# Order of ScalarE's work in a head loop, and which engine makes the low parts of some weights

**Profiler page.** One profiled execution on the slowest core, in us unless ns is written; L12 is line 12 of the kernel. 1 busy time (PEld: TensorE's weight loads), 2 busy tenths in 40 slices (PEclk: granted clock), 3 DMA queues, 4 the chain that ended last, 5 costly groups with the idle time before them and its releaser, 6 DMA issues.

```text
span 2204.2 us, 33173 instructions
## 1 busy us (share of the span) xinstructions
PE 2141.0 (97%) x12373; PEld 1838.1 (83%) x12373; DVE 1561.5 (71%) x2768; ACT 1296.2 (59%) x2162; POOL 91.7 (4%) x52
## 2 busy tenths in 40 slices
PE   8999999999999989999999998999999999999998
PEld 7888988888888966888788897878887888978887
DVE  6777877767677476767776766577666776868676
ACT  6665766556555266655665566446555655566554
POOL 0001000000002220000000001100001000000001
PEclk9999999999999999999999989999999999999999
DMA  6454345544553432455455331135544554435552
GB/s 266 181 197 152 135 163 201 200 178 174 194 196 139 171 123 77 175 198 202 151 201 180 151 134 39 58 128 207 200 153 177 201 189 156 154 121 190 197 191 86
DMA packets 64954, 362.97 MB, mean 165 GB/s; under 512 B 7512, under 2 KB 8280, under 8 KB 32792
## 3 DMA queue, kind: packets, MB, share of 16 engines
q1 hardware_dynamic: 64368, 360.31, 45.1%
q0 software_dynamic: 128, 0.26, 0.1%
q10 hardware_dynamic: 296, 0.27, 0.0%
HBM read 359.77 MB, written 1.05 MB: 164 GB/s over the span
## 4 chain that ended last, share of the span: by engine, by line
PE 82%; DVE 10%; ACT 5%; issue 1%; DMA 0%; POOL 0%; DVEq 0%; ACTq 0%; SPq 0%; POOLq 0%
PE ps L202 80%; DVE WL L120 4%; ACT work L192 2%; PE ps L207 2%; DVE work L120 2%; ACT WH L192 2%; ACT XBt L192 1%; DVE XBt L131 1%; DVE work L131 1%; DVE small L120 1%; DVE small L131 1%; DVE work L157 0%; DVE work L125 0%; ACT L192 0%; DMA ring<-wts 0%
## 5 line engine op out<-in xcount | busy, mean ns | idle before, releaser
L202 PE MATMUL ps<-XBt,WH 128*128 128x512 f32 (+1 forms) x4208 | 1215.2, 355 | 18.2 <-DVE WL L120 6.8
L120 DVE TENSOR_TENSOR WL<-ring,WH 128x1024 fp32r<-128x1024 f32 x636 | 786.6, 1237 | 370.9 <-ACT WH L192 326.8
L192 ACT ACTIVATE WH<-ring 128x1024 fp32r<-128x1024 f32 (+1 forms) x662 | 701.3, 1059 | 358.8 <-PE ps L202 295.7
L202 PE MATMUL ps<-XBt,WL 128*128 128x256 f32 x3384 | 897.0, 280 | 0.0
L202 PEld LDWEIGHTS ps<-XBt,WH 128*128 128x128 f32 x4208 | 730.9, 190 | 127.0 <-DVE XBt L131 13.6
L202 PEld LDWEIGHTS ps<-XBt,WL 128*128 128x128 f32 x3384 | 642.8, 190 | 26.2
L202 PE MATMUL ps<-WH,HHt 128*128 128x512 f32 x712 | 280.0, 393 | 1.0 <-DVE WL L120 0.7
L202 PE MATMUL ps<-WL,HHt 128*128 128x512 f32 x712 | 277.7, 390 | 0.0
L202 PE MATMUL ps<-WH,HLt 128*128 128x512 f32 x712 | 275.2, 390 | 0.0
L192 ACT ACTIVATE work<-ps 128x256 f32<-128x256 f32 (+5 forms) x454 | 184.5, 414 | 71.5 <-PE ps L202 39.8
L192 ACT ACTIVATE work<-work 128x256 f32<-128x256 f32 (+6 forms) x222 | 98.8, 445 | 177.9 <-DVE work L120 174.2
(11 more groups left out here) (134 smaller groups left out, 1204.4 us busy)
## 6 DMA issues: line engine op xcount, KB each, us to landing
ring<-wts SPq DMA_DIRECT2D x248, 1024.0 KB, 5.8
ring<-wts SPq DMA_DIRECT2D x179, 512.0 KB, 3.8
ring<-wts SPq DMA_DIRECT2D x1, 1152.0 KB, 4.9
ct<-cons SPq DMA_DIRECT2D x1, 1086.5 KB, 5.8
Xt<-x SPq DMA_DIRECT2D x4, 256.0 KB, 5.4
out<-Xt SPq DMA_DIRECT2D x4, 256.0 KB, 2.0
work<-wts SPq DMA_DIRECT2D x1, 512.0 KB, 5.6
ring<-wts SPq DMA_DIRECT2D x1, 288.0 KB, 6.3
```

The lines of the kernel that those rows point to most:

```text
L120: self.done(self.e and self.e.tensor_tensor(out, a, b, op), inc)
L192: self.done(self.e and self.e.activation(out, a, f, **kw), inc)
L202: inst = self.e and self.e.matmul(out, l, r, start=start, stop=stop)
```

**Starting point.**

| What | Value |
|---|---|
| median of 3 runs | 2202.64 us (2202.43 to 2203.32) |
| the profiled execution: its time | 2206.02 us |
| the profiled execution: its span | 2204.2 us |
| TensorE matmul busy | 2141.0 us (97%) |
| VectorE busy | 1561.5 us (71%) |
| ScalarE busy | 1296.2 us (59%) |
| GpSimd busy | 91.7 us (4%), 52 instructions |
| chain that ended last | TensorE 82%, VectorE 10%, ScalarE 5% |

**Reference program.**

```
p_slc = masked_softmax(ss, sel_mask)
o_slc = jnp.einsum('bgrqk,bgqkd->bqgrd', p_slc.astype(v_sel.dtype), v_sel)
...
p_win = masked_softmax(sw, win_mask)
o_win = jnp.einsum('bgrqk,bkgd->bqgrd', p_win.astype(v_win.dtype), v_win)
out = gb[..., 0:1] * o_cmp + gb[..., 1:2] * o_slc + gb[..., 2:3] * o_win
...
return out @ w_out
```

**Modification.** ScalarE's program is reordered within a step: the copy of turned half e of step n-2 is issued in front of the two exponentials of half e of step n, and no longer both copies behind all four exponentials. In `BUSY` six tiles of this mixer are added, `nsa_v` and `nsa_w`, so their low parts are made by VectorE alone; GpSimd loses those six instructions and its list is shortened to the ones left.

```diff
         BUSY = ("ab_q.0", ...
-                "ab_w1.0", "ab_w0.1", "ab_w1.1", "ev_gk.1", ...
+                "ab_w1.0", "ab_w0.1", "ab_w1.1", "nsa_v.0", "nsa_v.1", "nsa_w0.0", "nsa_w1.0", "nsa_w0.1", "nsa_w1.1", "ev_gk.1", ...
...
                 for n in range(NP + 3):
                     if n < NP:
                         c = st[:, n % 3, :]
-                        for e in range(2):
+                    m = n - 2
+                    for e in range(2):
+                        if 0 <= m < NP:
+                            A.wait_ge(f"nsa.t{m}{e}")
+                            if m >= 2:
+                                A.wait_ge(f"nsa.o{m - 2}")
+                            A.act(PT[:, m % 2, e, :], ps[f"nsa.t{m}{e}"][:, 0:384], ACT.Copy, inc=f"nsa.pt{m}{e}", back=2)
+                        if n < NP:
                             s = SM[:, n % 3, e, :]
                             A.wait_ge(f"nsa.mx{n}{e}")
                             for i in range(2):
                                 k, o = 2 * e + i, slice(128 * i, 128 + 256 * i)
                                 A.act(s[:, o], s[:, o], ACT.Exp, scale=-1.0, bias=c[:, k:k + 1], accum_out=c[:, 4 + k:5 + k],
                                       inc=f"nsa.ex{n}" if e and i else None, back=2)
-                    m = n - 2
-                    for e in range(2) if 0 <= m < NP else ():
-                        A.wait_ge(f"nsa.t{m}{e}")
-                        if m >= 2:
-                            A.wait_ge(f"nsa.o{m - 2}")
-                        A.act(PT[:, m % 2, e, :], ps[f"nsa.t{m}{e}"][:, 0:384], ACT.Copy, inc=f"nsa.pt{m}{e}", back=2)
                     m = n - 3
                     if m >= 0 and m % 2:
                         A.wait_ge(f"nsa.o{m}")
...
-                for piece in ("nsa_c0.0", "nsa_c0.1", "nsa_c1.0", "nsa_c1.1", "nsa_q0.0", "nsa_q0.1", "nsa_q1.0", "nsa_q1.1",
-                              "nsa_k0.0", "nsa_k1.0", "nsa_v.0", "nsa_v.1", "nsa_w0.0", "nsa_w1.0"):
+                for piece in ("nsa_c0.0", "nsa_c0.1", "nsa_c1.0", "nsa_c1.1", "nsa_q0.0", "nsa_q0.1", "nsa_q1.0", "nsa_q1.1"):
                     lo(G, ahead(piece))
```

More of the change, by code:

```diff
@@ L311, in build @@
         BUSY = ("ab_q.0", "ab_q.1", "ab_k.0", "ab_k.1", "ab_v.0", "ab_v.1", "ab_g.0", "ab_g.1", "ab_o.0", "ab_o.1", "ab_w0.0",
-                "ab_w1.0", "ab_w0.1", "ab_w1.1", "ev_gk.1", "ev_gq.0", "ev_gq.1", "ev_gv.0", "ev_gv.1", "ev_z.0", "ev_z.1", "ev_w0.0", "ev_w1.0", "ev_w0.1",
+                "ab_w1.0", "ab_w0.1", "ab_w1.1", "nsa_v.0", "nsa_v.1", "nsa_w0.0", "nsa_w1.0", "nsa_w0.1", "nsa_w1.1", "ev_gk.1", "ev_gq.0", "ev_gq.1", "ev_gv.0", "ev_gv.1", "ev_z.0", "ev_z.1", "ev_w0.0", "ev_w1.0", "ev_w0.1",
                 "ev_w1.1", "od_ix.1", "od_kv.0", "od_kv.1", "od_q0.0", "od_q0.1", "od_q1.0", "od_q1.1", "od_w0.0", "od_w1.0", "od_w0.1", "od_w1.1")
```

**Outcome.** The kernel needs nearly the same time, 0.23% less.

Over 16 runs each, the kernel before took 2204.16 us (median; 2202.43 to 2207.44) and the changed one 2198.95 us (2197.21 to 2204.7). The ratio is 0.9977 with a 95% interval of 0.9971 to 0.9984: about 5.1 us less, between 3.5 and 6.4 us. The profiled execution of the changed kernel took 2197.22 us, its span is 2195.4 us. That is 8.8 us less than the span before, so this pair of traces flatters the change.

A forecast was written before the change was run, and what follows sets the result against it. TensorE was taken to bound the kernel, with slack in the early head steps. Reorder 1.0, low parts 1.6 and clock 0.6 us summed to 3.2 us, so 2199.4 us, with 8 chances in 10 for 2195.8 to 2202.4 us.

The forecast's parts named there:

- The likeliest case: Whole kernel: time within 0.2% of before, chance 0.64, against 0.30 for faster and 0.06 for slower by over 0.2%.
- TensorE has slack only early, from 820 us on there is little to gain: Early head steps, 790 to 820 us: TensorE busy 15.31 of 20 us, gain expected; afterwards 19.08 of 20, little gain.
- The reorder gives 1.0 us in the early steps: Early head steps: turned halves reach TensorE about 0.9 us earlier, the next turn's wait swallowing most; 1.0 us in all.
- Two moved low parts save 0.8 us each: Where VectorE and GpSimd ran together: two of six moved pieces counted on the path, 0.80 us each, 1.6 us.
- The clock gives 0.6 us: Early steps: less idling may keep TensorE's clock; 0.91 over 20 us loses 1.8 us, 0.6 of it counted.
- The way to a slower kernel: Head steps: exponentials 0.84 us later delay reciprocal and next turn; half of that in 14 steps, 5.9 us; slower 0.06.

**Why the prediction was right, and where it was not.**

The main cause of the measured 5.1 us, with 2.1 to 2.3 us of them, is a joint effect of both halves of the change at the end of the head loop. The earlier copies alone gave a ratio of 0.9995 (0.9986 to 1.0003), the moved low parts alone 0.9998 (0.9989 to 1.0007), both together 0.9977 (0.9967 to 0.9986) on the same chip. At the end of the loop TensorE waits for VectorE's last probabilities. Before, VectorE stood still beside GpSimd there (two small products took 3.34 us, 1.15 us without GpSimd). Moving the low part alone trades this for 1.23 us of work and a wait of 0.90 us for ScalarE's high part; with the copies moved too, ScalarE is ahead and that wait is 0.34 us. TensorE's wait then is 1.34 us instead of 1.9 to 2.0, and it keeps its full clock: ten matmuls took 1.40 and not 2.45 to 2.54 us. The last stretch of the loop, from the turn (transpose) of head pair 13 to VectorE's last low part of the results, fell from 17.1 to 14.9 us in both traces of the change, and stayed at 17.0 with either part alone. With the reorder plus only the last two low parts it fell as well (14.85 us; ratio 0.9985, 0.9976 to 0.9993), and also with all low parts and no reorder, once ScalarE made the high part 0.63 us of work earlier (14.75 us; ratio 0.9981, 0.9972 to 0.9989).

The rest is smaller: 1.06 us from turn 7 to 13 by the earlier copies alone, some 0.75 us up to turn 7 by the moved low parts, and a varying amount of clock in the first steps.

The forecast was 2199.4 us, a gain of 3.2 us; the time was 2198.95 us and the gain 5.1. The likeliest case was a change within 0.2%, and the ratio's middle lies just beyond, at 0.23%. That the time came out within 0.5 us is luck: the gain was 1.9 us larger than forecast, and the 2202.64 us of three runs from which it was taken off lay 1.5 us below the median of 16 runs, 2204.16. The direction and the low part beside GpSimd were right, but most of the gain came from places that the forecast did not count. Step by step:

- *TensorE has slack only early, from 820 us on there is little to gain.* This step failed. The busy share of 19.08 in 20 us hid a wait of 0.48 us for ScalarE that split a turn, and further delays: turns 7 to 13 took 26.43 us before, 25.37 to 25.39 in all four kernels with the reorder, and 26.43 to 26.49 in all four without. And the largest single place, 2.25 us, lies behind 840 us, where no row was read.
- *The reorder gives 1.0 us in the early steps.* This is not borne out. With the copies alone moved, the second half of turn 1 started 1.13 and not 1.89 us after the first, a gain of 0.76 us, but nearly all of it was given back before turn 7: from turn 2 to 7 that kernel took 17.17 us and the one before 16.95, of which 0.45 were lost to the clock. Among the traces that kept the full clock there, first scores to turn 7 took 31.98 us with both halves of the change and 31.96 with all low parts moved and no reorder. In the kernel with both halves the copies' wait of 1.08 us behind step 5's low part went away and the next wait grew from 1.77 to 2.35, as forecast. The forecast also had both turned halves earlier by one pair of exponentials; by the program the first half moves ahead of two pairs.
- *Two moved low parts save 0.8 us each.* For the one in step 5 this holds nearly: with the low parts alone, turn 4 to turn 5 took 4.74 us, 0.72 less, and up to turn 7 the low parts take the loop from 32.73 us (copies alone moved) to 31.98 (both). For a second one, at the end of the loop, it does not: the last two low parts alone gave nothing (ratio 1.0001, 0.9992 to 1.001), as ScalarE's high part was not there yet. The forecast priced VectorE's standstill and not what the moved instruction itself waits for.
- *The clock gives 0.6 us.* Mis-sized. In the pair of traces it gave 1.57 us at the end and another 1.57 behind the waits of the first steps (18 matmuls took 3.37 us before and 2.25 after, and the turn behind them 1.26 and 0.81 us, by the starts). Only the end is steady over the traces; the first steps vary from trace to trace.
- *The way to a slower kernel: exponentials held up by the copies delay VectorE's reciprocal.* The delay is real but small: the reciprocals waited 2.5 us in 4 places for ScalarE, 0.5 us in 2 before, and not 0.42 us in each of 14 steps. ScalarE had idled 12.1 us in 10 places of the loop for VectorE's extremes. Now that is 3.3 us in 2 places, and part of the difference went into the copies; another part is a new wait for the turns (7.5 us in 6 places, 1.2 in 1 before).

What stays open is the exact share of the clock in the measured medians, since each kernel has one trace, or two for the whole change. Behind the loop, where all these programs are the same, three traces (before, and the low parts alone, all or the last two) took 1337.6 to 1337.7 us from the last low part of the results to the end of the span and the five others 1335.5 to 1336.0; whether a shorter loop leads to less slow clock behind it, or chance does, these runs do not show.

**What to carry to other kernels.**

When work moves from one engine to another, read not only what it frees but what it will itself wait for in its new place: here a high part that came 0.90 us late, on top of 1.23 us for the instruction itself, ate the whole gain of a removed standstill of 2.2 us. Two changes that measure as nothing alone can be worth 0.2% together, when each takes away one of two waits that end almost at the same time. The stretches with the least slack on average still hold waits; cut the loop at fixed events and compare stretch by stretch, over every trace of it, before calling a part of the path full. And an earlier start at one wait counts only if the next wait does not take it back: most of the 0.76 us that the copies gained in the first steps was gone a few turns later.

**What the runs showed of the hardware.**

Beside one GpSimd tensor_tensor of 128x1024 (2.35 to 2.53 us) VectorE nearly stands still: a low part took 3.26 and not 1.23 us, two products of 128x256 and 128x512 took 3.34 and not 1.15. The Trainium skill, in GPSIMD Engine Reference, section Specifications, says that GpSimd shares its interfaces to SBUF, the on-chip memory, with VectorE, with contention for VectorE's instructions that have two inputs in SBUF, among others. Both of these have two such inputs, so the traces agree.

TensorE's granted clock falls to the half (1.2 of 2.4 GHz) after some waits and not after others. At the end of the loop it fell after waits of 1.90 to 2.04 us in four traces out of four, and after waits of 1.23 to 1.34 us in none of four. But the length of the wait alone does not decide. Behind a single wait of 2.35 us around step 5's low part it fell in one of two traces of the same kernel, and behind waits of 2.29 us (the reorder alone) and 1.96 us (the reorder with the last two low parts) near the same place it did not fall. In the first steps turn 1 has two waits close together. Behind 1.27 to 1.28 and 1.34 us the clock fell in two traces of two, behind 0.82 and 1.34 us in one of two, behind 1.27 and 0.59 us in one of two, and behind 0.82 and 0.93 us in none of two. So at one and the same place shorter waits went with fewer losses, and one trace does not tell what a place costs on average. The Trainium skill, in TensorE: Matmul & The Clock Gate, section What's actually happening, says that the clock has these two levels, is set by how busy the array has been, and that the number of slow matmuls at a kernel's start varies from run to run; the traces here show such variation in the middle of a kernel too.
